# The compression network's matmuls of the first block: 62 columns of its own weight part instead of 124 of both

### Which function is being tuned?

```python
def compress(a, pe, w1, w2):          # a: 1 x 512 x 2 x 64, w1: 2048 x 256, w2: 256 x 64
    B, T, G, d = a.shape
    R = CMP_LEN // CMP_STRIDE         # 32 // 16 = 2
    n_cmp = (T - CMP_LEN) // CMP_STRIDE + 1   # 31
    seg = a.reshape(B, T // CMP_STRIDE, CMP_STRIDE, G, d)
    blocks = jnp.concatenate([seg[:, r:r + n_cmp] for r in range(R)], axis=2)
    blocks = blocks + pe[None, None, :, None, :]
    flat = blocks.transpose(0, 1, 3, 2, 4).reshape(B, n_cmp, G, CMP_LEN * d)
    return jax.nn.silu(flat @ w1) @ w2
```

### What does the change do?

Each matmul reads only the copy of the tokens that its weight part belongs to, 2 x 31 = 62 columns instead of 124. Both parts add into the same 62 columns of PSUM, and ScalarE reads the two halves of the hidden units from 2 x 62 adjacent columns. The number of matmuls and of weight loads, and the building of `DB`, stay as they were.

```diff
@@ ScalarE
                 elif kind == "cmph":
                     act_e.wait_ge(sems["tile"], nth("tile", l, T_CMP + 4 * i + 4))
                     tables["set"] = None
-                    nc.scalar.activation(hid[:, i, :, :], PS[:, 1 - i, 0:372].rearrange(
-                        "p (h a c) -> p h a c", h=2, a=3)[:, :, 1, :], ACT.Silu).then_inc(sems["hid"], 1)
+                    nc.scalar.activation(hid[:, i, :, :], PS[:, 1 - i, 0:4 * CMP_N].rearrange(
+                        "p (h c) -> p h c", h=2), ACT.Silu).then_inc(sems["hid"], 1)
@@ TensorE
                         part, j = pr // 8, pr % 8
-                        rhs = DB[:, i, :, :, :].rearrange("p a g (s j) -> p (a g) s j", j=8)[
+                        rhs = DB[:, i, part, :, :].rearrange("p g (s j) -> p g s j", j=8)[
                             :, :, part:part + CMP_N, j]
                         for hc in range(2):
-                            of = 186 * hc + 62 * (1 - part)
-                            ins = mm(PS[:, 1 - i, of:of + 124],
+                            of = 2 * CMP_N * hc
+                            ins = mm(PS[:, 1 - i, of:of + 2 * CMP_N],
                                      ring[:, t % RING, (pr % 4) * 256 + hc * P:(pr % 4) * 256 + hc * P + P],
                                      rhs, start=(pr == 0 and hc == 0), stop=(pr == 15), skip_group_check=True)
```

### What did one profiled run look like?

The page is one execution under the profiler, slowest core; times in us unless marked ns, Lnnn a source line. Parts: engine busy times, 40 slices in busy tenths (PEclk is TensorE's granted clock), DMA queues, the critical chain, the costliest instruction groups (busy, mean ns, idle before and its releaser), DMA issues.

```text
span 2785.8 us, 35617 instructions
## 1 busy us (share of the span) xinstructions
PE 2511.9 (90%) x12264; PEld 1852.8 (67%) x12264; DVE 1174.7 (42%) x1819; ACT 582.4 (21%) x1102; POOL 1118.9 (40%) x766
## 2 busy tenths in 40 slices
PE   6989898999998989898999989999988879888885
PEld 4868777888876768777888868766766533333332
DVE  5784576122246774675212344414466431111113
ACT  4323332111003323332111011022221221111111
POOL 4662103666666642105666755532225001111110
PEclk9999999999999999999999999999999789999997
DMA  4112101333222213002233322221114179999996
GB/s 141 61 38 76 46 9 53 98 98 98 91 92 73 63 32 98 24 2 76 93 96 98 119 80 84 91 84 46 38 46 159 54 286 407 407 409 404 409 409 273
DMA packets 78169, 373.35 MB, mean 134 GB/s; under 512 B 11233, under 2 KB 11361, under 8 KB 53345
## 3 DMA queue, kind: packets, MB, share of 16 engines
q1 hardware_dynamic: 71904, 360.23, 36.0%
q0 software_dynamic: 5280, 8.40, 0.9%
q10 hardware_dynamic: 864, 3.15, 0.3%
HBM read 368.06 MB, written 12.58 MB: 137 GB/s over the span
## 4 chain that ended last, share of the span: by engine, by line
PE 68%; DMA 13%; DVE 12%; issue 3%; POOL 2%; ACT 2%; SPq 0%; DVEq 0%; POOLq 0%; ACTq 0%
PE PS L1928 15%; PE PS L1930 15%; PE PS L1929 15%; DMA arena<-w_up 12%; PE PS L2350 4%; PE PS L2455 4%; PE PS L2039 2%; PE PS L2311 2%; PE PS L2305 2%; PE PS L2341 1%; PE PS L1991 1%; PE PS L2482 1%; PE PS L1978 1%; DVE arena L1203 1%; DVE sq L1626 1%
## 5 line engine op out<-in xcount | busy, mean ns | idle before, releaser
L607 POOL TENSOR_SCALAR whi<-ring 128x1024 fp32r<-128x1024 f32 x254 | 288.2, 1135 | 1095.4 <-PE PS L1930 898.2
L610 POOL TENSOR_TENSOR wlo<-ring,whi 128x1024 fp32r<-128x1024 f32 x254 | 641.5, 2526 | 21.2
L1929 PE MATMUL PS<-xl,whi 128*128 128x512 f32 x1376 | 541.0, 393 | 0.0
L1928 PE MATMUL PS<-xh,whi 128*128 128x512 f32 x1312 | 525.7, 401 | 15.0 <-POOL wlo L610 6.9
L1930 PE MATMUL PS<-xh,wlo 128*128 128x512 f32 x1312 | 515.2, 393 | 0.0
L2455 PE MATMUL PS<-arena,xraw 128*64 128x512 f32 x512 | 251.8, 642 | 62.5 <-DMA arena<-w_up 61.8
L1929 PEld LDWEIGHTS PS<-xl,whi 128*128 128x128 f32 x1376 | 261.8, 190 | 52.8 <-issue 2.9
L1928 PEld LDWEIGHTS PS<-xh,whi 128*128 128x128 f32 x1312 | 248.6, 190 | 69.9 <-issue 10.6
L1930 PEld LDWEIGHTS PS<-xh,wlo 128*128 128x128 f32 x1312 | 248.2, 189 | 52.8
L2456 PE MATMUL PS<-arena,xraw 128*64 128x512 f32 x512 | 252.9, 644 | 0.0
L2455 PEld LDWEIGHTS PS<-arena,xraw 128*64 128x64 f32 x512 | 70.6, 147 | 207.9 <-issue 206.4
(11 more groups left out here) (422 smaller groups left out, 3929.6 us busy)
## 6 DMA issues: line engine op xcount, KB each, us to landing
ring<-ring_w SPq DMA_DIRECT2D x280, 512.0 KB, 3.5
arena<-w_gate SPq DMA_DIRECT2D x64, 1024.0 KB, 25.2
arena<-w_up SPq DMA_DIRECT2D x64, 1024.0 KB, 27.5
xraw<-w_down SPq DMA_DIRECT2D x32, 1024.0 KB, 28.9
arena<-w_down SPq DMA_DIRECT2D x30, 1024.0 KB, 28.8
arena<-y_dram SPq DMA_DIRECT2D x8, 512.0 KB, 7.5
xT<-xT_in SPq DMA_DIRECT2D x2, 1024.0 KB, 6.9
out<-arena SPq DMA_DIRECT2D x4, 512.0 KB, 2.6
```

The source lines that it names most:

```text
L607: nc.gpsimd.tensor_scalar(hi, ring[:, t % RING, :], 1.0, 0.0, ALU.mult, ALU.add).then_inc(sems["whi"], 1)
L610: nc.gpsimd.tensor_tensor(wlo[:, t % RING, :], ring[:, t % RING, :], hi, ALU.subtract).then_inc(sems["split"], 1)
L1928: mm(out, a[0], b[0], start=start, stop=False)
L1929: mm(out, a[0], b[1], start=False, stop=False)
```

### What were the times without the change?

| | before |
|---|---|
| time, median of 3 runs | 2786.39 us (2786.34 to 2790.05) |
| span of the profiled execution | 2785.8 us |
| TensorE matmuls busy | 2511.9 us (90%) |
| TensorE weight loads busy | 1852.8 us (67%) |
| VectorE busy | 1174.7 us (42%) |
| ScalarE busy | 582.4 us (21%) |
| GpSimd busy | 1118.9 us (40%) |
| the changed matmuls (L2039) on the chain that ended last | 2% |
| matmuls of L2039: records, busy | 256, 58.4 us (mean of one with 124 columns 404 ns) |

### What was predicted before the run?

TensorE was taken to bound the kernel where the change acts. Four products at 7.1 us less give 28.6: 2786.4 - 28.6 = 2757.8, plus about 0.5 for near misses, 2758.3 us, range 2755 to 2765.

### Faster or slower?

Run time stayed within half a per cent, down by 0.41%.

| | before | after |
|---|---|---|
| median of 20 runs each | 2786.28 us (2784.3 to 2793.62) | 2775.29 us (2761.7 to 2790.06) |
| ratio after to before | | 0.9959 (95% interval 0.9949 to 0.9969) |
| span of the profiled execution | 2785.8 us | 2777.7 us |
| granted TensorE clock, mean of the span | 0.954 | 0.948 |

By the ratio the change made the kernel 0.41% faster, about 11.4 us, where 28 us were forecast. The time lies outside the predicted range of 2755 to 2765 us. The runs after also spread more widely, over 28 us instead of 9.

A forecast was written before the change was run, and what follows sets the result against it.

The forecast's parts named there:

- The saving in the matmuls: Four compression products, two per layer: 62 instead of 124 columns take 7.2 to 7.3 us each, 7.1 less, 28.6 in all.
- just fit: Before the attention: VectorE's key splits end 12.4 us after the first product; its next needed work would come at 12.6.
- some tenths of a microsecond per layer may be lost: Near misses of ScalarE and VectorE beside the shortened compression products; about 0.5 us added to the forecast time.
- Everything later shifts: After the compression products: all later work moves earlier with the saving, 2786.4 - 28.6 = 2757.8 us.
- The prediction's way to a slower time: Idle moments before the attention move closer, granted clock falls, attention takes over 30 us more, about 2795 us; slower 0.01.

### Why was the prediction right in its saving and wrong in its time?

**The saving in the matmuls was right.** The prediction said that a product of the compression network is slow because of how its columns are read (every eighth element), that its time goes with their number, and that 7.1 us per product would go, 28.6 in all. Each product takes 7.35 us instead of 14.41, 7.06 less, 28.2 in all. That the step of eight elements is the reason was not tested by itself, as no run changed the step alone; 512 adjacent columns take 433 ns per record, 0.85 ns each, and the 124 and 62 stepped ones 1.8 to 1.9 ns each.

**The step that failed: that VectorE's splits of the keys "just fit", and that some tenths of a microsecond per layer may be lost.** A split cuts a float32 tile into a high and a low part; VectorE does it for the keys, GpSimd for the weights. The key splits' end was placed 12.4 us behind the first product by their durations before the change, without asking what would run beside them. GpSimd's splits of the first two output projection tiles wait for the second compression product: for a slot of the weight ring that it frees and the transfer that refills it, and for its third quarter. Before, they ran from 285.0 to 292.1 us, in the 7.4 us in which VectorE was idle. After, they start at 272.6, and VectorE's key splits at 273.1. Two VectorE instructions of 0.69 us take 2.7 each and two more 1.4: 5.6 us per layer, and the attention starts 5.2 us later than by the products' saving alone. That is 10.4 of the 28.2 us in the two layers.

**This collision is the main cause of the missing gain, and it is shown.** The kernel became faster because the four products give 28.2 us; it gained 11.4 us instead of the forecast 28.1, and 10.4 of the missing 16.7 were lost to the collision ahead of the two attentions. With only the values' product narrow, which brings GpSimd's start onto the key splits, the attention came 1.9 us sooner per layer instead of 7.1, and the kernel took 2787.9 us against 2785.5, no gain at all (ratio 1.0003, interval 0.9991 to 1.0016). With only the keys' product narrow, which leaves GpSimd behind the key splits, the full 7.1 us per layer were kept and it took 2773.7 us (0.995). One half of the change thus gives as much as both, which took 0.9959. Holding GpSimd until the key splits were over moved the long times onto the four VectorE instructions that come next (1.5 and 2.7 us instead of 0.75 and 0.69), with no clear gain on the change (0.9957); holding it until those were over too gave 2766.7 us against 2786.5 (0.9921) and brought the attention 3.0 us forward per layer. Replacing the two splits' 3.4 us of work each by one short instruction, which leaves out the high and low split of these tiles, brought the attention's start 4.1 us forward per layer, most of the 5.2, and took 2769.8 us against 2786.5 (0.9926).

The Trainium skill, SBUF — State Buffer, section "SBUF: two separate sides", says that a GpSimd instruction that reads SBUF and a VectorE instruction with two SBUF inputs take turns on a shared pair of ports, held for a whole instruction while the other one blocks. The trace agrees: after the change VectorE's second key split starts at 274.54 us, while GpSimd's tensor_tensor runs from 274.07 to 276.73, and ends at 277.28, 0.55 us behind it, where it takes 0.69 us undisturbed:

```profile
274.54 2.74 DVE L1259 TENSOR_TENSOR xl<-arena,xl 64x512 fp32r<-64x512 f32 x1
```

The same stretching stood in the trace before, elsewhere: one of VectorE's additions at the start of the second layer's feed-forward network took 2.77 us while GpSimd's tensor_tensor ran, and 0.68 us without it.

```profile
1299.17 2.77 DVE L1145 TENSOR_TENSOR arena<-arena 128x512 f32<-128x512 f32 x1
```

**"Everything later shifts" failed too.** The prediction took all that follows the attention's start to come earlier by the same time. The change's stretches to the attention are 2 x 8.9 = 17.8 us shorter, yet the measured gain is 11.4: on average 6.4 us were lost further on, 9.9 in the profiled execution. There, 2.1 us went between the first attention's start and the second layer's first product. About 4.4 of the other 7.8 went at the start of the second layer's feed-forward network, and 2.9 ahead of it in that layer. At the feed-forward network, these are VectorE's seven additions and TensorE after them, after the change:

```profile
1281.84 10.62 DVE L1145 TENSOR_TENSOR arena<-arena 128x512 f32<-128x512 f32 x7
```

```profile
1292.52 1.53 PE L2129 MATMUL PS<-arena,mats 128*128 128x512 f32 x2 [4.58 <-DVE arena L1145]
...
1294.70 0.63 PE L1930 MATMUL PS<-xh,wlo 128*128 128x512 f32 x1
1295.12 0.63 PE L1928 MATMUL PS<-xh,whi 128*128 128x512 f32 x1
```

and before:

```profile
1294.83 7.84 DVE L1145 TENSOR_TENSOR arena<-arena 128x512 f32<-128x512 f32 x7
```

```profile
1302.72 1.13 PE L2129 MATMUL PS<-arena,mats 128*128 128x512 f32 x2 [0.45 <-DVE arena L1145]
```

The additions take 2.8 us more, with GpSimd's splits under two of them instead of one; TensorE waits 4.58 us instead of 0.45 and then runs some matmuls at the lower of its two clock levels, 0.43 us apart instead of 0.23. The eight profiled executions have 16 such places, one per layer. The seven additions take 10.6 us in five of them: in the second layer after the change and with only the values' product narrow, in the first layer with GpSimd held until the key splits are done, and in both layers with GpSimd's splits shortened. These are the five in which TensorE needed 171.7 us or more from the attention's start to the feed-forward network's first matmul; in the other eleven it needed 171.2 or less, and the additions took 7.8. So this second collision falls where the attention ran late. It was read from the traces and not isolated by a run, and how often it falls so in executions without a trace is open.

**The clock was named as the danger, with another size.** The prediction's way to a slower time was a falling clock over the whole attention, over 30 us more, and about 2795 us. It gave no row for the 30 us, and 30 us on top of its own 2758 would be 2788. The clock did fall with the longer wait: its mean from the first product to the attention is 0.91, where it was 0.99 before. Most of the low clock in the attention is not new: its first 12 us ran at 0.61 before the change and at 0.67 after it in the first layer (0.63 and 0.54 in the second). But over the attention's first 60 us the mean fell from 0.89 to 0.85 in the first layer and from 0.90 to 0.88 in the second, and from 0.93 to 0.90 between 100 and 150 us in the second. If the pace goes with the clock, these are an estimated 2.4 and 2.7 us; the way from the attention's start to the feed-forward network's first matmul took 1.9 and 2.9 us more (171.2 and 171.9 instead of 169.3 and 169.0). So about 4.8 us of the 9.9 lost in this execution go with a lower clock, and what lowered it is open: with TensorE's wait filled by matmuls the clock was 1.00 until the attention, yet 0.86 over its first 60 us, and the same way was 1.6 and 1.7 us longer than before. That kernel took 2769.4 us against 2785.5 (0.9932, interval 0.9917 to 0.9947), less than the change alone. Its profiled execution differs from the change's mainly behind the second attention's start, where it does not have the second collision; one execution does not show that this is what the filling brings.

### What carries over to other kernels?

When a stage gets shorter, list which engines it releases through its freed buffers, and check what their work will lie beside; an instruction's duration in a trace holds only beside the neighbours it was measured with. GpSimd work that reads SBUF and VectorE work with two SBUF inputs on the critical path should be kept apart by order, and a hold needs a free stretch to move the work into, or the collision only moves. If one half of a change gives all of the gain, as the keys' product did here (0.995 against 0.9959 for both), try the halves apart.

### What did the runs show of the hardware?

- One float32 matmul with 128x128 weights leaves two records. With every eighth element read, 124 columns take 225 ns per record and 62 take 115 ns; 128 adjacent columns take 110 ns and 512 take 433 ns. The attention's matmuls with 31 columns take about 114 ns per record, so fewer than 62 stepped columns may bring nothing; no run tried it.
- A VectorE instruction of 128x31 elements with two SBUF inputs took 1.20 us instead of 0.20 while GpSimd was splitting a tile; one of the same size with one input in PSUM, 0.1 us ahead of it, took 0.20, and the copies from PSUM ahead of that kept their 1.18 us for four. A small instruction can thus wait for five times its own duration, and those that read an input from PSUM were left alone. Three small ones cost 2.2 us in that kernel.
- GpSimd pays too: beside VectorE's 64x512 key splits its tensor_tensor took 2.66 us instead of 2.35, and its tensor_scalar 1.41 and 1.48 instead of 1.05. Beside the 128x31 instructions the two kept 2.35 and 1.04.
- A 6.9 us wait of TensorE was followed by small matmul records of 0.64 us instead of 0.41; with matmuls in the wait the same record was 0.41. TensorE then waited 1.27 us and 0.58 us more around the attention's first matmuls, and the clock of its first 12 us was 0.72 all the same.
